# Decode attention taken in two halves of four sequences, with the second half's key pages and the first half's value pages in turns

**Trace summary.** One profiled execution on the slowest core, in us unless ns is written; L12 is line 12 of the kernel. 1 busy time (PEld: TensorE's weight loads), 2 busy tenths in 40 slices (PEclk: granted clock), 3 DMA queues, 4 the chain that ended last, 5 costly groups with the idle time before them and its releaser, 6 DMA issues.

```text
span 2027.5 us, 35723 instructions
## 1 busy us (share of the span) xinstructions
PE 1821.3 (90%) x13417; PEld 1659.4 (82%) x13417; DVE 1334.7 (66%) x2466; ACT 946.9 (47%) x1693; POOL 494.1 (24%) x411
## 2 busy tenths in 40 slices
PE   4999989999999318999999859999899998999997
PEld 4898759999999103399999859999889875899996
DVE  5998796555576984265546876554789879555544
ACT  2456664453344771145434454533445666445333
POOL 2500501441120232244211005411140050144111
PEclk9999989999999558999999979999999998899998
DMA  6464493655567797945555507555535449465540
GB/s 182 125 187 139 113 273 111 211 183 170 166 214 235 264 376 282 352 151 187 166 166 158 178 4 246 177 185 166 155 120 174 138 116 271 126 196 183 183 149 22
DMA packets 317968, 365.02 MB, mean 180 GB/s; under 512 B 7802, under 2 KB 290978, under 8 KB 317750
## 3 DMA queue, kind: packets, MB, share of 16 engines
q1 hardware_dynamic: 296068, 287.41, 45.2%
q0 software_dynamic: 20560, 74.62, 10.0%
q10 hardware_dynamic: 1216, 1.35, 0.2%
HBM read 340.79 MB, written 23.15 MB: 179 GB/s over the span
## 4 chain that ended last, share of the span: by engine, by line
PE 62%; DVE 18%; issue 8%; ACT 5%; POOLq 2%; DVEq 2%; DMA 2%; POOL 1%; ACTq 0%; SPq 0%
PE G L529 17%; PE G L530 17%; PE G L531 17%; DVE wlo L1526 5%; ACT whi L974 3%; DVE sums L1848 2%; DVE pg L1909 2%; DVE pg L1907 2%; PE A L492 1%; DVE xbc L1697 1%; PE A L930 1%; POOLq L1435 1%; PE A L835 1%; PE G L643 1%; PE A L634 1%
## 5 line engine op out<-in xcount | busy, mean ns | idle before, releaser
L1526 DVE TENSOR_TENSOR wlo<-raw,whi 128x2048 fp32r<-128x2048 f32 x234 | 547.8, 2341 | 336.7 <-ACT whi L974 336.6
L974 ACT ACTIVATE whi<-raw 128x2048 fp32r<-128x2048 f32 x234 | 448.0, 1914 | 571.9 <-PE G L531 567.7
L529 PE MATMUL G<-xH,whi 128*128 128x264 f32 x2112 | 606.4, 287 | 24.2 <-DVE xL L1587 13.4
L530 PE MATMUL G<-xH,wlo 128*128 128x264 f32 x2112 | 601.0, 285 | 0.0
L531 PE MATMUL G<-xL,whi 128*128 128x264 f32 x2112 | 600.5, 284 | 0.0
L529 PEld LDWEIGHTS G<-xH,whi 128*128 128x128 f32 x2112 | 400.5, 190 | 34.3 <-issue 18.8
L530 PEld LDWEIGHTS G<-xH,wlo 128*128 128x128 f32 x2112 | 400.7, 190 | 0.1
L531 PEld LDWEIGHTS G<-xL,whi 128*128 128x128 f32 x2112 | 398.7, 189 | 0.0
L529 PE MATMUL G<-aH,whi 128*128 128x264 f32 x1024 | 293.6, 287 | 8.5 <-DVE wlo L1526 8.5
L531 PE MATMUL G<-aL,whi 128*128 128x264 f32 x1024 | 292.1, 285 | 0.0
L530 PE MATMUL G<-aH,wlo 128*128 128x264 f32 x1024 | 292.1, 285 | 0.0
(11 more groups left out here) (406 smaller groups left out, 3067.9 us busy)
## 6 DMA issues: line engine op xcount, KB each, us to landing
raw<-in_mlp_w_up SPq DMA_DIRECT2D x64, 1024.0 KB, 5.4
raw<-in_mlp_w_down SPq DMA_DIRECT2D x64, 1024.0 KB, 5.2
raw<-in_ssd_w_in SPq DMA_DIRECT2D x48, 1024.0 KB, 5.4
pg<-in_cache_k POOLq DMA_DIRECT2D x64, 512.0 KB, 5.6
pg<-in_cache_v POOLq DMA_DIRECT2D x40, 512.0 KB, 6.9
raw<-in_ssd_w_out SPq DMA_DIRECT2D x16, 1024.0 KB, 7.5
raw<-in_ple_w_gate SPq DMA_DIRECT2D x16, 1024.0 KB, 5.1
raw<-in_moba_w_qkv SPq DMA_DIRECT2D x12, 1024.0 KB, 5.1
```

Of the source, the lines that this page charges most:

```text
L529: mm(o, whi[u % 2][:, k, w], act_h[:, x, :], start=first, stop=False)
L530: mm(o, wlo[u % 2][:, k, w], act_h[:, x, :], start=False, stop=False)
L974: fn(whi[u % 2][:], raw[(u + 2) % 4][:], ACT.Copy).then_inc(s_hi, 1)
L1526: V.tensor_tensor(wlo[u % 2][:], raw[(u + 2) % 4][:], whi[u % 2][:].bitcast(F32), ALU.subtract).then_inc(s_lo, 1)
```

**Old kernel.**

| | before |
|---|---|
| median of 3 runs | 2030.44 us (2025.73 to 2032.26) |
| the profiled execution | 2029.18 us, span 2027.5 us |
| TensorE busy | 1821.3 us, 90% |
| VectorE busy | 1334.7 us, 66% |
| ScalarE busy | 946.9 us, 47% |
| GpSimd busy | 494.1 us, 24% |
| granted TensorE clock, mean | 0.943 |

**Computes.**

```python
# one decoding sequence b, one head h; pages of K and V come from a pool through table[b]
gate  = q . mean(K[block])            # 4 blocks of 256 past keys
sel   = top_k(gate, 3)                # so the weakest block is left out
s     = (q @ K[sel].T, q . k_new) * 128 ** -0.5
p     = softmax(s)
out   = p @ (V[sel], v_new)
# the prompt: the same with 256 positions, one block, a causal mask
```

**Patch.** The eight sequences are taken in two halves of four. When the first 32 key pages are scored, a softmax is made for that half alone (32 rows instead of 64, the scores read from PSUM, block by block in the exponential). The remaining 24 key pages that GpSimd has yet to fetch (40 to 63) are then fetched in turns with value pages 4 to 27, where value pages 0 to 31 use four buffers only; TensorE multiplies them and works on heads 0 to 3 in between, and VectorE and ScalarE have the steps of those heads at fixed places among the key pages. The queries of sequences 4 to 7 share one PSUM buffer, A[1], since A[0] now holds the first half's sums; TensorE makes queries 5, 6 and 7 after groups 2, 4 and 6 of value pages. The second half's softmax comes after key page 63, and value pages 32 to 63 after it, through twelve buffers. The two weight splits of the output projection that stood beside the end of the qkv projection are held until after the last key page, and a clearing of `pm` goes from VectorE to GpSimd.

```diff
+
+        def value_slot(t):
+
+            if t < 32:
+                return ring[t % PGX], s_px[t % PGX], 16 * (t // PGX + 1)
+            turn, k = (t - 32) // RING, (t - 32) % RING
+            if k < PAGES:
+                return ring[PGX + k], s_pg[k], 16 * (NB + turn + 1)
+            return ring[k - PAGES], s_px[k - PAGES], 16 * (NB + turn + 1)
+
+        def query_bank(n):
+            return A[n % 2] if n < 4 else A[1]
...
-                        pe.wait_ge(s_kd, PAGES * (n - 1))
+                        pe.wait_ge(s_kd, PAGES * (n - 1 if n < 4 else n))
                     for c in range(2):
-                        t_ = mm(A[n % 2][:, c, :], ident[0:NB, n:n + 1].to_broadcast([NB, P]),
+                        t_ = mm(query_bank(n)[:, c, :], ident[0:NB, n:n + 1].to_broadcast([NB, P]),
...
-                for n in range(2, NB):
-                    query(n)
-
-
-                pe.wait_ge(s_kall, 1)
-                for j in range(PAGES):
-                    tr(A[0][0:64, j // 4, (j % 4) * P:(j % 4 + 1) * P], ms["sS"][:, j, :], P)
-                mm(bank[3][0:64, 0:1], ms["qk"][:].rearrange("p b h -> p (b h)"), ones[:, 0:1],
-                   start=True, stop=True).then_inc(s_sT, 1)
-                pe.wait_ge(s_sP, 1)
-                for j in range(PAGES):
-                    tr(bank[2][:, j * 64:(j + 1) * 64], ms["sR"][:, j * P:(j + 1) * P], 64)
-                mm(bank[3][:, 0:64], ones[0:64, :], ms["dg"][:], start=True, stop=True).then_inc(s_sPT, 1)
-
+                query(2)
+                query(3)
+
+
+                def scores_T(f):
+
+                    pe.wait_ge(s_kall, f + 1)
+                    o = (G[0], A[1])[f]
+                    if f == 0:
+                        pe.wait_ge(s_row, 3)
+                    for j in range(PAGES):
+                        t_ = tr(o[0:32, j // 4, (j % 4) * P:(j % 4 + 1) * P], ms["sS"][:, j, 32 * f:32 * f + 32], P)
+                    if f == 0:
+                        for e in range(2):
+                            t_ = mm(bank[6][0:32, e:e + 1], ms["qk"][:, 4 * e:4 * e + 4, :].rearrange("p b h -> p (b h)"),
+                                    ones[:, 0:1], start=True, stop=True)
+                    t_.then_inc(s_sT, 1)
+
+                def shares_T(f):
+
+                    pe.wait_ge(s_sP, f + 1)
+                    o = (bank[7], bank[2])[f]
+                    for j in range(PAGES):
+                        tr(o[:, j * 32:(j + 1) * 32], ms["sR"][:, j * P:(j + 1) * P], 32)
+                    mm(o[:, 256:288], ones[0:32, :], ms["dg"][:], start=True, stop=True).then_inc(s_sPT, 1)
                 def front(hh):
                     if hh == 0:
-                        pe.wait_ge(s_row, 3)
+                        pe.wait_ge(s_pr, 5)
...
-                        pe.wait_ge(s_pr, half + 1 if n == 0 else NB + 1)
+                        pe.wait_ge(s_pr, half + 1 if n == 0 else 10)
                     for c in range(4):
                         t = 4 * i + c
-                        s, turn = t % RING, t // RING
-                        if s < PGX:
-                            pe.wait_ge(s_px[s], 16 * (turn + 1))
-                        else:
-                            pe.wait_ge(s_pg[s - PGX], 16 * (NB + turn + 1))
+                        buf, landed, count = value_slot(t)
+                        pe.wait_ge(landed, count)
                         for e in range(2):
                             t_ = mm(A[n][32 * c:32 * c + 32, e, :], pm[:, t % PAGES, half, :],
-                                    ring[s][:, 4 * e:4 * e + 4, :].rearrange("p h d -> p (h d)"),
+                                    buf[:, 4 * e:4 * e + 4, :].rearrange("p h d -> p (h d)"),
...
+                query(4)
+                scores_T(0)
+                shares_T(0)
                 front(0)
                 for i in range(2 * NB):
                     h = i // 2
+                    if i == 8:
+                        scores_T(1)
                     if i % 2:
                         if h + 1 < MH:
                             front(h + 1)
                         weights_T(h)
                     elif h:
                         head_sum(h - 1)
-                    if i == 11:
+                    if i == 8:
+                        shares_T(1)
+                    if i == 13:
                         gather(0)
                     quad(i)
+                    if i in (2, 4, 6):
+                        query(4 + i // 2)
...
-            def splits(st, evac=None, norm=None, extra=None):
+            def splits(st, evac=None, norm=None, extra=None, held=0):
                 def body(it):
                     for u in range(unroll_of(st)):
-                        split(st, it, u)
+                        if not (held and it * unroll_of(st) + u >= st["n"] - held):
+                            split(st, it, u)
...
-                splits(stage[1, "qkv"], beside_qkv, norm=3)
+                splits(stage[1, "qkv"], beside_qkv, norm=3, held=2)
                 query_rows(1, G[0])
                 query_rows(2, G[1])
-                for t in range(keys_after(11)[-1] + 1, NB * PAGES):
-                    key_sums(t)
-                act.wait_ge(s_sR, 1)
-                fn(ms["sR"][:, 0:1025], ms["sR"][:, 0:1025], ACT.Exp, scale=SCALE, bias=ms["gsc"][:, 2:3],
-                   accum_out=ms["gsc"][:, 3:4]).then_inc(s_sE, 1)
+
+                def exponentials(f):
+
+                    act.wait_ge(s_sR, f + 1)
+                    o = (G[0], A[1])[f]
+                    for b in range(BLOCKS):
+                        fn(ms["sR"][:, b * 256:(b + 1) * 256], o[0:32, b // 2, (b % 2) * 256:(b % 2 + 1) * 256], ACT.Exp, scale=SCALE,
+                           bias=ms["gbias"][:, b:b + 1], accum_out=ms["gexp"][:, b:b + 1])
+                    fn(ms["gexp"][:, BLOCKS:BLOCKS + 1], ms["gown"][:, f:f + 1], ACT.Exp, scale=SCALE, bias=ms["gsc"][:, 2:3]).then_inc(s_sE, 1)
...
-                weigh(0)
-                for hh in range(MH):
-                    if hh == 4:
-                        summed(0)
+                for t in range(keys_after(11)[-1] + 1, NB * PAGES):
+                    key_sums(t)
+                    if t == 32:
+                        exponentials(0)
+                    for hh in range(5):
+                        if t == (36, 39, 46, 54, 62)[hh]:
+                            weigh(hh)
+                        if t == (38, 44, 52, 60, -1)[hh]:
+                            turned(hh)
+                split(stage[1, "qkv"], 2, 2)
+                exponentials(1)
+                split(stage[1, "qkv"], 2, 3)
+                for hh in range(4, MH):
                     turned(hh)
                     if hh + 1 < MH:
                         weigh(hh + 1)
+                    if hh == 5:
+                        act.wait_ge(s_pr, 10)
+                        summed(0)
...
-                def value_page(turn, s):
-
-                    if isinstance(turn, int) and turn == 0:
-                        if s >= PGX:
-                            pool.wait_ge(s_kd, PAGES * (NB - 1) + s - PGX + 1)
-                            pool.wait_ge(s_ka, PAGES * (NB - 1) + s - PGX + 1)
+                def value_early(turn, k):
+
+                    if not (isinstance(turn, int) and turn == 0):
+                        pool.wait_ge(s_vd, turn * PGX + (k - PGX + 1))
+                    page(t_in["cache_v"], turn * PGX + k, ring[k], s_px[k])
+
+                def value_late(t):
+
+                    if t < 32 + PAGES:
+                        pool.wait_ge(s_kd, t + 25)
+                        pool.wait_ge(s_ka, t + 25)
                     else:
-                        pool.wait_ge(s_vd, turn * RING + (s - RING + 1))
-                    page(t_in["cache_v"], turn * RING + s, ring[s], s_px[s] if s < PGX else s_pg[s - PGX])
+                        pool.wait_ge(s_vd, t - RING + 1)
+                    buf, landed, _ = value_slot(t)
+                    page(t_in["cache_v"], t, buf, landed)
                 for j in range(PAGES):
                     key_page(0, j)
-                with gp.Fori(1, NB - 1) as it:
+                with gp.Fori(1, 3) as it:
                     for j in range(PAGES):
                         key_page(it, j)
                 pool.wait_ge(s_mm, stage[1, "qkv"]["g0"] + 12)
-                for s in range(PGX):
-                    value_page(0, s)
-                for j in range(PAGES):
-                    key_page(NB - 1, j)
-                for s in range(PGX, RING):
-                    value_page(0, s)
-                turns = NB * PAGES // RING
-                with gp.Fori(1, turns) as it:
-                    for s in range(RING):
-                        value_page(it, s)
-                for s in range(NB * PAGES - turns * RING):
-                    value_page(turns, s)
+                for k in range(PGX):
+                    value_early(0, k)
+                gp.memset(pm[:], 0.0).then_inc(s_pm, 1)
```

(160 more changed lines are left out.)

**Outcome.** New time over old: 1.0153, so slower.

| | before | after |
|---|---|---|
| median | 2029.25 us (4 runs) | 2057.87 us (4 runs, 2057.27 to 2061.55) |
| ratio after to before | | 1.0153, 95% interval 1.0135 to 1.0171 |
| the profiled execution | 2029.18 us, span 2027.5 us | 2057.59 us, span 2056.0 us |
| TensorE busy | 1821.3 us | 1841.7 us |
| VectorE busy | 1334.7 us | 1336.8 us |

The change costs 28.6 us. Only TensorE is busy for longer, by 20 us, and that with 13,437 instructions instead of 13,417: the work has hardly grown, so the time is in waits. The output projection starts at 892.7 us instead of 863.2, which is 29.5 us later: all of the loss lies in the attention stage.

A forecast was written before the change was run, and what follows sets the result against it. A ring of dependences at keys 40, 48 and 56 was taken to bound attention: key 63 at 829, second softmax 14 us, values and heads 42 us, to 885 against 856, 28 us lost: 2057 us, range 2036 to 2075.

The forecast's parts named there:

- the ring of dependences: Attention, keys 40, 48, 56: query waits for a value group, its last page for earlier key scores; 28 us lost overall.
- The turn of eight keys: Attention, between boundaries: sixteen fetches, 21 us, plus landing, group, query and first score; about 30 us, 12 us before.
- The dates: Attention, trace's clock: key 31 near 702, first group 722, key 40 753, key 56 813, key 63 829, end 885.
- the price of the other side: Attention, only work counting: half the values, 42 us, under keys growing 15 us; some 25 us gained, 2005 us.
- The softmax's wait: Attention, 755.9 to 771.4 us before: softmax holds everything; counting work only, the change would fill this wait.

The follow-up runs named there:

- run 23: Not a label: "that run", then 23 key pages. The run left out queries 5, 6 and 7 against the kernel as changed; 2024.31 us, ratio to before 0.9988.

**Why the prediction was right, and which of its steps missed.**

- **The main cause.** The change loses 28.6 us because queries 5, 6 and 7 stand in TensorE's in-order queue behind a group of value pages whose last page GpSimd fetches only after the scores just before. VectorE stood idle for 18.7, 18.2 and 18.6 us at keys 40, 48 and 56. With the three queries left out (keys 40 to 63 scored with query 4) the kernel took 2024.31 us instead of 2057.87; with the three merely moved one group earlier it took 2027.91 us, the same as before the change.
- **The direction and the total** were forecast as slower at 2057 us; 2057.87 was measured. The forecast named the ring of dependences and its links, and the chain of waits shows those links one after the other: landing 5.4 to 6.3 us, end of the group 1.90 us, query 1.92 us, first key, sixteen fetches.
- **The turn of eight keys** (once around the ring) was put at about 30 us and took 33.1 and 33.5. The terms given for it add to 32 to 34 us: 21 for the fetches, 6.8 for a landing, 1 for the end of a group, 2 to 4 for the query, 1.4 for the first score. So the total was added up too low. One by one the first turn measured 3.4 us from the start of the first score to the first fetch, 20.1 from that fetch to the sixteenth, 5.8 for the landing, 1.9 for the end of the group and 1.9 for the query. The fetches were put at 1.30 us each from the DMA engines' rate for 512 KB; that was the wrong owner of nearly the right number. With half of every early value page left out, the fetches stayed 1.31 to 1.37 us apart and a turn still took 31.6 and 31.7 us: GpSimd's own time for a fetch sets the pace, and only the landing shrank, from 6.0 to 4.8 us.
- **The dates** of the sum were near: key 31 was put near 702 us and was done by 697, the first group near 722 (716), key 40 at 753 (749), key 56 at 813 (815.5), the second softmax at 14 us (12.4), the second half of values and heads at 42 us (42.4). An early start of 5 us and two turns, each put 3 us too short, nearly cancelled, so part of the exact total is luck.
- **The step that missed** is the price of the other side: that without the ring some 25 us would be gained, 2005 us. With the queries left out the kernel took 2024.31 us, 3.5 us under the 2027.85 of the kernel before (ratio 0.9988, 95% interval 0.9977 to 1.0). The forecast laid half of the values, 42 us, under the keys and let the keys' stretch grow by 15 us only; in that run the last key page was done at 797.2 us, against 755.9 in the kernel before, 41 us later. Most of that is the fetches: key and value pages come through the same GpSimd queue. In that run 23 key and 24 value pages, fetched in turns, came 1.37 us apart on the mean; at the paces of the kernel before (1.43 us a key page, set by VectorE, and 1.31 us a value page) the same 47 pages one after the other come to 1.37 us each as well. Overlapping them hid almost nothing.
- **The softmax's wait** was to be filled as well. It came back instead: GpSimd stood 15.7 us before the fetch of value page 4, where in the kernel before it had stood 16.8 us before value page 12 (the row below), and the second softmax takes 12.4 us on the chain. A softmax for half the rows leaves almost as long a wait as one for all, probably because its short steps stand one behind the other whatever the number of rows; that reason was not tested.

```profile
774.51 0.53 POOL L1436 DMA_DIRECT2D pgx<-in_cache_v  x1 [16.84 <-issue]
```

- **The order on TensorE cuts both ways.** With the three queries moved two groups earlier, VectorE's waits for them fell to 3.1 us or less, yet the kernel took 2047.09 us: a value group then stood behind a query that waits for scores (the queries of sequences 4 to 7 share one buffer, so the next is made only when the last key of the one before is scored), its four buffers came free late, and GpSimd stopped 6 to 10 us a turn. Whether another order, or a second buffer for the queries, would gain more than 3.5 us wasn't tried.

**What to carry to other kernels.**

Before two phases are laid side by side, ask which queue paces each one: here both were paced near one page fetch each 1.3 to 1.4 us, so interleaving them hid almost nothing. Then follow the ring that the interleaving makes: an in-order engine that serves both streams ties every small item (a query) to the landing of the big one (a page) ahead of it, and the loss is the landing and the fetches behind it, once a turn. Where the item stands in the queue is worth 30 us here, with no change in work.

**What the runs showed of the hardware.**

In the turns of keys and values most page fetches from GpSimd, page number read from a table first, follow the last by 1.31 to 1.37 us, of which the fetch instruction is 0.53 us, and that is the same with every second one of 256 instead of 512 KB; with 512 KB each it comes to 380 to 400 GB/s, so that the DMA engines looked like the limit. Four value pages in a row outside the turns followed each other by 1.15 us (833.17 to 836.64 us as changed), so the pace is not the same everywhere. At a granted clock of 1.00 a value page's four matmul records took 1.90 us by themselves, and the sixteen of four pages that were all there 1.87 us. The four records of a query took 3.78 us when TensorE had been idle and its granted clock was 0.50 (1.2 GHz), and 1.92 us at 1.00 (2.4 GHz) between value groups.
